# Half-size slots for the opening products, and 7 products of quarter blocks for the second block's first projections

## The edit

The three opening products of 512 columns become six of 256, each in half of a slot, and between the modulation's slots they stand one to one after the first three. In the second block `vb`, `va`, `qa`, `ka` and `gate_ab` are loaded as twos of column tiles and made by `pair`, 24 times 7 products; the first 8 twos have the tokens stationary (`tokens=True`). The weight differences (`TX`) lie where the residual `X` was, and the token sums (`SH`) where the S5 tables were, so both are written to `kept` in HBM and read back after the last two. DVE adds the products into `STAGE`, and ACT takes them from there. The recurrence's levels, its scores, the attention and the gates are spread anew over the 24 twos.

```diff
-    ("qkb", "ab_w_in_2", 3072, 2, 16, 128), ("vb", "ab_w_in_2", 4096, 2, 16, 128),
-    ("va", "ab_w_in_2", 2048, 2, 16, 128), ("qa", "ab_w_in_2", 0, 2, 16, 128),
-    ("ka", "ab_w_in_2", 1024, 2, 16, 128), ("gate_ab", "ab_w_in_2", 5136, 4, 16, 128),
+    ("qkb", "ab_w_in_2", 3072, 2, 16, 128), ("vb", "ab_w_in_2", 4096, 2, 2, 256),
+    ("va", "ab_w_in_2", 2048, 2, 2, 256), ("qa", "ab_w_in_2", 0, 2, 2, 256),
+    ("ka", "ab_w_in_2", 1024, 2, 2, 256), ("gate_ab", "ab_w_in_2", 5136, 4, 2, 256),
...
 for _g in range(3):
     _mod = [("mod", _g + 1, s, k) for s in range(2) for k in range(4)]
-    for _i in range(3):
-        OPENING += _mod[:2 + (_i > 0)] + [("product", _g, _i, 0)]
-        _mod = _mod[2 + (_i > 0):]
-OPENING += [("product", 3, i, 0) for i in range(3)]
-OPENS = (A2, A2 + 512, A1)
+    for _i in range(6):
+        _n = 3 if _i == 0 else 1
+        OPENING += _mod[:_n] + [("product", _g, _i, 0)]
+        _mod = _mod[_n:]
+OPENING += [("product", 3, i, 0) for i in range(6)]
+OPENS = (A2, A2 + 256, A2 + 512, A2 + 768, A1, A1 + 256)
...
+        kept = nc.dram_tensor("kept", (2, P, 4096), F32).ap()
...
+        TX, SH = at(0, 4, HT, P), [at(36080 + 1024 * i, HT, P) for i in range(4)]
...
-                    load(wi[:, 4 * g:4 * g + 4, OPENS[s]:OPENS[s] + 512], j % 4, 512)
+                    load(wi[:, 4 * g:4 * g + 4, OPENS[s]:OPENS[s] + 256], j % 4, 256, size=1024)
...
-            def pair(p, x, tb, mid=None, first=0):
+            def pair(p, x, tb, mid=None, first=0, tokens=False):
...
+                def product(o, w, z, **kw):
+
+                    return pe.matmul(o, z, w, **kw) if tokens else pe.matmul(o, w, z, **kw)
+
                 for o, f, m, t in ((psum[:, a, 0:P], 0, 0, 0), (psum[:, a, P:2 * P], 1, 0, 1),
                                    (psum[:, b, 3 * P:4 * P], 1, 1, 6)):
                     for j in range(HT):
-                        mm = pe.matmul(o, quarters(s0 + j // 4, f, m)[:, j % 4], x(t, j), start=(j == 0),
-                                       stop=(j == HT - 1))
+                        mm = product(o, quarters(s0 + j // 4, f, m)[:, j % 4], x(t, j), start=(j == 0),
+                                     stop=(j == HT - 1))
...
                     for j in range(HT):
-                        mm = pe.matmul(o, tb[:, i, j, :], x(t, j), start=(j == 0), stop=(j == HT - 1))
...
             def open_product(q, mid=None):
 
-                _, g, i, _ = OPENING[q]
-                w = slot(q % 4, 512)
-                c = "act" if i < 2 else "dve"
-                for h in range(2):
-                    b = 2 * i + h
-                    if h == 1 and mid is not None:
+                _, g, b, _ = OPENING[q]
+                slot(q % 4, 2 * P)
+                w = ring[:, q % 4, 0:1024].rearrange("p (k n) -> p k n", n=2 * P)
+                c = "act" if b < 4 else "dve"
+                if g == 0:
+                    take(b, c)
+                    pe.matmul(psum[:, b, :], OPENZERO[:, 0:P], OPENZERO[:, :], start=True, stop=False)
+                for k in range(4):
+                    if b == 0:
+                        pe.wait_ge(sem("input_tile"), n["input_tile"].next())
+                    if k == 2 and mid is not None:
                         mid()
-                    if g == 0:
-                        take(b, c)
-                        pe.matmul(psum[:, b, :], OPENZERO[:, 0:P], OPENZERO[:, :], start=True, stop=False)
-                    for k in range(4):
-                        if h == i == 0:
-                            pe.wait_ge(sem("input_tile"), n["input_tile"].next())
-                        for m in range(2):
-                            mm = pe.matmul(psum[:, b, m * T:(m + 1) * T], w[:, k, (2 * h + m) * P:(2 * h + m + 1) * P],
-                                           HL[:, 4 * g + k, :], start=False, stop=g == 3 and k == 3 and m == 1)
-                            if h == k == m == 0:
-                                leave(mm, q % 4)
-                    if g == 3:
-                        mm.then_inc(sem(full(c, b)), n[full(c, b)].up())
+                    for m in range(2):
+                        mm = pe.matmul(psum[:, b, m * T:(m + 1) * T], w[:, k, m * P:(m + 1) * P],
+                                       HL[:, 4 * g + k, :], start=False, stop=g == 3 and k == 3 and m == 1)
+                        if k == m == 0:
+                            leave(mm, q % 4)
+                if g == 3:
+                    mm.then_inc(sem(full(c, b)), n[full(c, b)].up())
...
-                    pe.wait_ge(sem("qa_ready"), n["qa_ready"].next())
+                pe.wait_ge(sem("ab_taken"), 13 + i // 2)
                 b = 4 + i % 2
...
-            def beside_ab(base):
-
-                def side(q):
-                    t = base + q
-                    if t == 0:
-                        pe.wait_ge(sem("vb_ready"), n["vb_ready"].next())
-                        pe.wait_ge(sem("levels_ready"), n["levels_ready"].next())
-                    if t in (3, 5, 7, 9):
-                        head_values(GLA, (t - 3) // 2, 2)
-                    if t < 8:
-                        level_scores(GLA, t // 2, t % 2)
-                    if t == 11:
-                        head_sums(GLA["SQ"], 0, 2)
-                    if 18 <= t <= 34 and t % 2 == 0:
-                        if t > 18:
-                            dil_values((t - 20) // 2)
-                        if t < 34:
-                            dil_scores((t - 18) // 2)
-                    elif 18 < t < 34:
-                        dil_turn((t - 19) // 2)
-                return side
+            def within_ab(i):
+
+                if i == 5:
+                    pe.wait_ge(sem("levels_ready"), n["levels_ready"].next())
+                if 5 <= i < 13:
+                    level_scores(GLA, (i - 5) // 2, (i - 5) % 2)
+                elif i == 13:
+                    head_sums(GLA["SQ"], 0, 2)
+                if 15 <= i < 23:
+                    dil_values(i - 15)
+                if 14 <= i < 22:
+                    dil_scores(i - 14)
+
+            def behind_ab(i):
+                if i == 6:
+                    pe.wait_ge(sem("ab_taken"), 4)
+                if i in (6, 8, 10, 12):
+                    head_values(GLA, (i - 6) // 2, 2)
+                if 14 <= i < 22:
+                    dil_turn(i - 14)
...
-            beside_tokens("vb", H2, "act", alone)
-            beside_tokens("va", H2, "act", beside_ab(0))
-            beside("qa", H2, "act", beside_ab(8))
-            beside("ka", H2, "act", beside_ab(16))
-            beside("gate_ab", H2, "act", beside_ab(24))
+
+            pe.wait_ge(sem("input_sums"), n["input_sums"].next())
+            for i in range(24):
+                pair(i, halves(H2, SH), TX, mid=lambda i=i: within_ab(i), tokens=i < 8)
+                behind_ab(i)
 
             def last_gated(k):
-                if k == 0 or k == KT - 1:
-                    n["gated"].n = KT - 1 if k == 0 else KT
+                if k in (0, KT - 2):
+                    n["gated"].n = KT - 2 if k == 0 else KT
                     pe.wait_ge(sem("gated"), n["gated"].now())
...
+            def taken(i):
+                act.wait_ge(sem("pair_ready"), n["pair_ready"].next())
+                for m in range(2):
+                    z, k = STAGE[:, 4 * (i % 2) + 2 * m:4 * (i % 2) + 2 * m + 2, :], 2 * (i % 4) + m
+                    tile = lambda y, k: y[:, k, :].rearrange("p (a t) -> p a t", a=2)
+                    if i < 8:
+                        ins = A((VB, VA)[i // 4][:, :, k * P:(k + 1) * P], z, ACT.Copy)
+                    elif i < 12:
+                        ins = A(tile(QA, k), z, ACT.Copy, scale=float(P) ** -0.5)
+                    elif i < 16:
+                        ins = A(tile(KA, k), z, ACT.Copy)
+                    else:
+                        ins = A(tile(GATE2, 2 * (i - 16) + m), z, ACT.Silu)
+                ins.then_inc(sem("ab_taken"), n["ab_taken"].up())
+
+            for i in range(24):
+                if i == 13:
+                    root(GLA["SQ"][:, 0:4, :])
+                if 14 <= i < 22:
+                    dil_exps(i - 14)
+                    dil_turned(i - 14)
...
+            pool.wait_ge(sem("tables_made"), n["tables_made"].next())
+            pool.dma_start(kept[1], at(36080, 4096)).then_inc(sem("load_tables_out"), 16)
+            pool.wait_ge(sem("residual_made"), n["residual_made"].next())
+            pool.dma_start(kept[0], at(0, 4096)).then_inc(sem("load_residual_out"), 16)
+            pool.wait_ge(sem("load_tables_out"), 16)
+            pool.wait_ge(sem("load_residual_out"), 16)
+            pool.wait_ge(sem("sums_left"), n["sums_left"].next())
+            pool.dma_start(at(0, 4096), kept[0]).then_inc(sem("load_kept_residual"), 16)
+            pool.dma_start(at(36080, 4096), kept[1]).then_inc(sem("load_kept_tables"), 16)
 
...
-            def levels(f, g):
+            def levels(f, g, first=1, last=LEVELS):
```

(149 more changed lines are left out.)

## What the kernel has to compute

```python
def first_block(...):
    mod_l = jnp.split(silu_c @ w_mod[l] + b_mod[l], 6, axis=-1)
    ...
    hl = modulate(rms_norm(xl, norm1_g[l]), mod_l[0], mod_l[1])   # h * (1 + scale) + shift
    zl = hl @ w_in[l] + b_in[l]
    ...                      # convolution, spatial gating and attention branches, then the hidden layer
    return rms_norm(xl, final_g)

def ab_layer(h, w_in, gla_w_gate, gla_b_gate, gla_norm_g, w_out):
    z = h @ w_in                                   # (256, 2048) @ (2048, 7184)
    qa, ka, va, qb, kb, vb, g_low, gate = jnp.split(z, AB_SPLIT, axis=-1)
    ya = dilated_attention(qa.reshape(sh_a), ka.reshape(sh_a), va.reshape(sh_a)).reshape(B, S, DSW_WIDTH)
    log_a = jax.nn.log_sigmoid(g_low @ gla_w_gate + gla_b_gate) / GLA_TAU
    ob = chunked_gated_linear_attention((qb * GLA_DK ** -0.5).reshape(sh_k), kb.reshape(sh_k),
                                        vb.reshape(B, S, GLA_HEADS, GLA_DV), log_a.reshape(sh_k))
    yb = head_rmsnorm(ob, gla_norm_g)
    y = jnp.concatenate([ya, yb], axis=-1) * jax.nn.silu(gate)
    return y @ w_out

def second_block(x, ...):
    h = x.astype(jnp.float32)
    for l in range(DEPTH_2):                       # l = 0: ab_layer, l = 1: cd_layer
        hn = rmsnorm(h, norm_g[l])
        h = h + (ab_layer if l % 2 == 0 else cd_layer)(hn, ...)
    return rmsnorm(h, final_g)

def reference(...):
    return second_block(first_block(x, c, ctx, ...), ...)
```

## Baseline

| | |
|---|---|
| median of 3 runs | 3202.68 us (3200.07 to 3205.72) |
| profiled execution's own time | 3200.63 us |
| its span | 3198.6 us |
| PE busy, share | 3127.8 us, 98% |
| DVE busy, share | 1744.8 us, 55% |
| ACT busy, share | 339.4 us, 11% |
| HBM read | 542.75 MB |
| `vb`, from 2184 to 2241 us: PE, DVE busy | 57.00, 21.54 us |
| `va`, from 2241 to 2317 us | 76.00, 21.38 us |
| `qa` and part of `ka`, from 2317 to 2400 us | 83.00, 17.84 us |
| rest of `ka`, `gate_ab`, from 2400 to 2525 us | 125.00, 22.41 us |

### Profiler output for the unedited kernel

One profiled execution on the slowest core, in us unless ns is written; L12 is line 12 of the kernel. 1 busy time (PEld: TensorE's weight loads), 2 busy tenths in 40 slices (PEclk: granted clock), 3 DMA queues, 4 the chain that ended last, 5 costly groups with the idle time before them and its releaser, 6 DMA issues.

```text
span 3198.6 us, 47003 instructions
## 1 busy us (share of the span) xinstructions
PE 3127.8 (98%) x20687; PEld 2766.9 (87%) x20698; DVE 1744.8 (55%) x2691; ACT 339.4 (11%) x644; POOL 60.5 (2%) x116
## 2 busy tenths in 40 slices
PE   6899999999999999999999999999999999999998
PEld 3588854478889999999999999989988898899998
DVE  1039855412216577766666677763211164996665
ACT  1010000013230000011110000001002101100010
POOL 0000000020000000000000000000000000000000
PEclk9899998999999999999999999999999999999999
DMA  8888865774445555755555555555355554554443
GB/s 303 289 263 267 270 214 185 262 184 119 125 125 158 170 162 171 181 160 171 171 159 167 164 171 170 162 144 145 107 145 134 144 170 132 146 145 119 119 144 120
DMA packets 656599, 548.01 MB, mean 171 GB/s; under 512 B 23909, under 2 KB 619456, under 8 KB 647693
## 3 DMA queue, kind: packets, MB, share of 16 engines
q1 hardware_dynamic: 628224, 467.69, 49.1%
q0 software_dynamic: 10832, 70.41, 6.0%
q10 hardware_dynamic: 17341, 6.90, 0.9%
HBM read 542.75 MB, written 2.22 MB: 170 GB/s over the span
## 4 chain that ended last, share of the span: by engine, by line
PE 94%; DMA 4%; DVE 2%; issue 0%; ACT 0%; ACTq 0%; SPq 0%; DVEq 0%; POOLq 0%
PE psum L451 39%; PE psum L483 13%; PE psum L472 9%; PE psum L544 5%; PE psum L608 3%; DMA arena<-w_mod 2%; PE psum L851 2%; PE psum L850 2%; PE psum L844 2%; PE psum L510 2%; PE psum L841 2%; PE psum L839 2%; PE psum L849 2%; PE psum L836 2%; PE psum L721 1%; PE psum L503 1%
## 5 line engine op out<-in xcount | busy, mean ns | idle before, releaser
L451 PE MATMUL psum<-arena,ring 128*128 128x256 f32 (+2 forms) x5632 | 1298.5, 391 | 7.9 <-DVE arena L2089 7.2
L451 PEld LDWEIGHTS psum<-arena,ring 128*128 128x128 f32 x5632 | 1066.5, 191 | 221.1 <-issue 84.5
L483 PE MATMUL psum<-arena 128*128 128x128 f32 x3584 | 409.5, 275 | 0.3 <-DVE arena L1693 0.3
L483 PEld LDWEIGHTS psum<-arena 128*128 128x128 f32 x3584 | 404.7, 192 | 0.5 <-DVE arena L1693 0.5
L472 PE MATMUL psum<-arena,ring 128*128 128x128 f32 x2688 | 309.4, 275 | 0.0
L472 PEld LDWEIGHTS psum<-arena,ring 128*128 128x128 f32 x2688 | 305.0, 192 | 0.3
L1681 DVE TENSOR_TENSOR arena<-ring 128x2048 f32<-128x2048 f32 x56 | 128.3, 2292 | 187.8 <-PE psum L483 187.7
L1821 DVE SCALAR_TENSOR_TENSOR arena<-arena,cvec 128x2048 f32<-128x2048 f32 x60 | 141.0, 2350 | 78.8 <-DMA arena<-w_mod 77.5
L544 PE MATMUL psum<-ring,arena 128*128 128x128 f32 x1536 | 173.2, 275 | 0.0
L544 PEld LDWEIGHTS psum<-ring,arena 128*128 128x128 f32 x1536 | 172.5, 192 | 0.5 <-issue 0.4
L1662 DVE TENSOR_TENSOR arena<-arena 128x512 f32<-128x512 f32 (+6 forms) x248 | 122.7, 495 | 15.6 <-DVE arena L2546 5.8
(11 more groups left out here) (315 smaller groups left out, 3014.3 us busy)
## 6 DMA issues: line engine op xcount, KB each, us to landing
ring<-w_ff SPq DMA_DIRECT2D x128, 1024.0 KB, 5.9
ring<-w_in SPq DMA_DIRECT2D x104, 1024.0 KB, 6.4
arena<-w_mod POOLq DMA_DIRECT2D x64, 1024.0 KB, 6.7
ring<-ab_w_in SPq DMA_DIRECT2D x56, 1024.0 KB, 5.6
ring<-cd_w_in SPq DMA_DIRECT2D x48, 1024.0 KB, 5.8
ring<-w_mod SPq DMA_DIRECT2D x32, 1024.0 KB, 8.1
ring<-w_o SPq DMA_DIRECT2D x16, 1024.0 KB, 5.7
ring<-ab_w_out SPq DMA_DIRECT2D x16, 1024.0 KB, 5.7
```

The costliest lines, as they stand in the source:

```text
L451: mm = pe.matmul(psum[:, s, m * N:(m + 1) * N], w[:, k, m * P:(m + 1) * P], x(k)[:, 0:N], start=(j == 0), stop=(j == kt - 1))
L483: mm = pe.matmul(o, tb[:, i, j, :], x(t, j), start=(j == 0), stop=(j == HT - 1))
```

## Forecast, written ahead of the run

The prediction took TensorE to bound both places, with the opening alternating between two limits. From 3202.7 us it took 32 us for the stage and 12 us for the opening, 3158.7 us; it predicted 3159 us, range 3144 to 3177.

## On the chip

Run time went down by 1.5%.

The kernel took 3157.01 us (median of 4 runs, 3154.94 to 3161.55), against 3204.2 us for the kernel before, 4 runs in turn with it: ratio 0.9853, 95% interval 0.9837 to 0.9869, so 42 to 52 us less. The forecast was 3159 us. The profiled execution of after is the slowest of its four (3161.55 us, span 3159.7 us), that of before one of the fastest (3200.63 us), so the two traces differ by only 38.9 us. Four runs of a kernel whose times spread over 17 us (see the experiments) leave its median loose: the 26 later runs of the kernel before had a median of 3198.8 us, 41.8 us above this result.

The account below looks back on a forecast made before the run.

Parts of the forecast that it names:

- The stage: Second block's first projections: 24 twos at 12.51 us in place of 13.82 or 14.30 save 35.3 us; net -32 us.
- The wait given back at the end: End of the second block's first projections: last products combined and two tiles gated before the output product, about 3 us.
- No regular stall on VectorE: Second block's twos: VectorE's work is at most 11.9 us a two, under TensorE's 12.51 us on the mean.
- The residual: End of the second block's first projections: its way out and back is covered by four output tiles of 6.91 us.
- The opening: Kernel's start, alternating between two transfer limits: half-size loads taken in turn save 4 us for each of three groups, -12 us.
- The even split: Opening: the same 4 us saved in each of its three groups.
- The opening's cause: Opening: loads half as large, in turn with the modulation's, release slots more evenly; claimed for the -12 us.
- The total: Whole kernel: 3202.7 - 32 - 12 = 3158.7 us, predicted as 3159 us; faster by over 0.2% given 0.95.
- the forecast of 44 us: Whole kernel: the gain expected from -32 us in the second block's first projections and -12 us in the opening.

## Review

### Why the prediction was right

The main cause is the smaller number of matmuls in the second block's first projections, called the stage here: 7 products of quarter blocks in place of 8 for every two tiles of 128 columns (a two). There TensorE never waited before the change, and it waits 2.4 us in 340 us after it. A two costs 12.51 us with 7 products, against 13.82 us with the weights stationary and 14.30 us with the tokens stationary. The changed stage alone, with the opening of before, took 3166.67 us, 32 us less than the kernel before by the medians and 29 to 41 us less by the interval of the ratio. With one product of each two made a second time the stage grew from 340.41 to 383.26 us, the 43 us of the added matmuls, and the kernel was back at 1.0006 of the time before. The smaller part of the gain, 8 to 10 us, is the opening's, and its cause is not fully separated (below).

- **The stage, forecast 35 us less matmul time and 3 us given back at its end.** Right. The stage went from 372.6 to 340.4 us, 32.2 us less for 32 forecast. The wait given back at the end was 2.22 us; 35.3 - 2.2 = 33.1. Of the remaining 0.9 us, 0.2 us is a second wait for VectorE, told in the next point, and 0.4 us the eight turns of the attention's probabilities, 0.38 us each in place of 0.33 us; the rest is not assigned to a row.
- **No regular stall on VectorE, at most 11.9 us of work a two.** Right, with room: it was busy 235.6 of the stage's 340.4 us, 9.8 us a two. Its sums for the next two are ready in time because differences start as soon as TensorE has used the old ones. The one place where it was late cost TensorE 0.2 us: ahead of a turn of the attention's probabilities, since the 2.29 us difference stands on VectorE between the exponentials and their scaling.
- **The residual, which makes room for the differences by going out to HBM and back, is covered.** Right. Its way out began at 2147 us, 30 us ahead of the stage, and the trace has no wait for it. VectorE got it back 8.35 us after the request and had waited 2.24 us for it; TensorE had output tiles to make until 20 us later. The Trainium skill, "DMA: Bandwidth & Descriptors", section "Anatomy of one DMA — SWDGE (gpsimd) path", gives about 2.0 us plus the bytes over 436 GB/s, an estimate of 6.8 us for these 2 MB; the trace has some 8.3 us, beside another 2 MB read and the weight ring's loads, so the trace does not bear out the estimate here.
- **The opening, forecast 12 us as 4 us for each of three groups.** Right in direction, and a little too large. The 4 us were chosen and not added up from rows, so that 12 us lies near the measured gain is partly luck. The half-size slots and the new order alone gained 9.6 us by the ratio (5 to 14), 8.0 by the medians. The even split did not show. With three modulation slots ahead of the first product in place of two, that product started at 61.10 us and not at 55.59 us. The three groups of opening products, each from the end of the one before (the first from its modulation sums at some 52 us), took 42.1, 43.0 and 41.9 us before and 41.3, 36.6 and 38.4 us after. But a second trace with the old opening had 43.8, 40.6 and 37.4 us, and a second with the new one 42.7, 36.9 and 37.7 us, so only the second group is shorter in both than in either of the old, by 3.8 to 6.4 us.
- **The opening's cause, named as slots released more evenly.** Borne out in part. TensorE's waits for both kinds of loads were 36.6 and 34.0 us in the two traces with the old opening, 28.6, 28.2 and 25.3 us in the three with the new one. With half-size slots in the old order they were 30.5 us and the kernel took 3196.57 us, against 3190.82 us with the new order, so the order has a part of its own. What the prediction left out is TensorE's granted clock: from 130 to 170 us it was 0.88 in the trace of before and 1.00 in that of after, and over whole executions its mean had a median of 0.988 in 26 runs before and 0.991 in 9 runs with the new opening. At the same mean of 0.990 the new opening was only some 2 us faster. No run separates the clock's part from the shorter waits, or shows which brought the other.
- **The total, 3159 us.** Measured 3157.01 us. By the ratios the two parts measured by themselves make 34.9 + 9.6 = 44.5 us, and the whole change 47 us (42 to 52); by medians against the same 26 runs of before they make 32.1 + 8.0 = 40.1 us, and the whole change 41.8 us. They add up within what is measured, and the forecast of 44 us lies between. That the total came within 2 us is closer than its parts were known.

### What to carry to other kernels

Where TensorE has no idle time in a stage, price a change of its arithmetic by the chain of waits: the time of one unit in each form, times the units, less the wait at the stage's end. Then price the helper engine per unit, old work of the stage included, and look for the one place where its results are needed soonest. Where a ring of slots alternates between long and short consumers, sum the waits for all loads of the ring, not for one array: with half-size slots in the old order the waits for `w_in` fell to 6.4 us and those for `w_mod` rose to 24.1 us. And compare timed runs at the same mean granted clock before a few microseconds are put down to one cause.

### What the runs showed of the hardware

The same opening took 6.85 us more or less from one execution to the next. In the trace of before the first tile after it started at 199.59 us, in that of the kernel with only the stage changed, whose opening is the same, at 192.74 us. The granted clock from 130 to 170 us, before:

```profile
130.00:170.00 40.00, 33.37 (x171) 23.21 (x170) 1.72 (x6) 2.48 (x3) 0.00 (x0) 0.88 0.71 256
```

and with only the stage changed:

```profile
130.00:170.00 40.00, 33.51 (x194) 23.82 (x194) 3.15 (x12) 2.48 (x3) 0.00 (x0) 1.00 0.83 298
```

At the same place, behind a wait of 2.2 and of 2.4 us for the same load, 16 products took 10.09 us in the one and 7.17 us in the other. The mean clock of 0.88 is a mix of the two levels, 2.4 and 1.2 GHz. In the trace of before it was 0.66 from 110 to 115 us, behind a wait of 2.24 us for a load, and 0.50 from 125 to 130 us, behind one of 4.90 us. But it was also 0.50 from 490 to 500 us, where TensorE's row is busy for the whole 10 us, with small matmuls, and no wait stands ahead of them. The Trainium skill, "TensorE: Matmul & The Clock Gate", section "What's actually happening", says that the clock follows how busy the engine has been. The two stretches of the opening agree with it in that the lower clock stands behind waits; the stretch at 490 us shows that a full row in the profile does not mean the higher clock. Why one execution of the opening fell and the other didn't, behind nearly the same waits, the traces do not show.

So a pair of traces is no measure of a change in this opening; repeated timed runs, with the granted clock of each, are. Among the 26 runs of the kernel before, the four with a mean granted clock of 0.985 or 0.986 took 3204.7 to 3210.1 us, the five with 0.990 took 3193.2 to 3194.4 us.
